# Mixer memory re-laid so that one mixer's inputs load while another runs; RWKV shift on unpadded rows

**Trace summary.** How to read it: one execution, slowest core, us unless ns; L and a number is a source line. 1 busy time by engine, 2 the same in 40 slices (tenths; PEclk the granted TensorE clock), 3 DMA queues, 4 the chain that set the end, 5 groups by cost and what they waited for, 6 DMA issues and landing times.

```text
span 2302.9 us, 39740 instructions
## 1 busy us (share of the span) xinstructions
PE 2155.7 (94%) x15845; PEld 2089.1 (91%) x15845; DVE 779.5 (34%) x1152; ACT 749.6 (33%) x876; POOL 1315.5 (57%) x552
## 2 busy tenths in 40 slices
PE   6989899998889999999989889999999999999996
PEld 6988899887788999899989779999999999999995
DVE  4363434445553322344765551111100011111333
ACT  4342343342432222143323333333333333333331
POOL 5554564444664444356666446666666666666663
PEclk9998999998999999899999879999999999999998
DMA  5643554336453333246664324444455444444452
GB/s 199 192 156 107 191 174 137 119 123 178 146 156 106 124 109 110 83 131 207 223 228 148 110 84 150 149 147 153 139 148 147 156 150 146 146 148 148 143 149 90
DMA packets 137377, 336.71 MB, mean 146 GB/s; under 512 B 35253, under 2 KB 64285, under 8 KB 136642
## 3 DMA queue, kind: packets, MB, share of 16 engines
q1 hardware_dynamic: 120194, 310.56, 43.6%
q10 hardware_dynamic: 17088, 24.77, 3.0%
HBM read 311.41 MB, written 23.88 MB: 146 GB/s over the span
## 4 chain that ended last, share of the span: by engine, by line
PE 40%; issue 38%; POOL 20%; DVE 1%; POOLq 1%; ACT 0%; DVEq 0%
POOL w_lo L1362 20%; PE bank L1380 13%; PE bank L1381 13%; PE bank L1382 13%; DVE mix L1831 0%; DVE xres L1834 0%; POOLq L1357 0%; POOLq L1361 0%; DVE rstd L1700 0%; DVE term L1810 0%; DVE term L1807 0%; DVE a_lo L1813 0%; POOLq L1362 0%; ACT a_hi L1666 0%; PE bank L1393 0%
## 5 line engine op out<-in xcount | busy, mean ns | idle before, releaser
L1362 POOL TENSOR_TENSOR w_lo<-w_raw,w_hi 128x1024 fp32r<-128x1024 f32 (+1 forms) x548 | 1315.3, 2408 | 954.1 <-ACT w_hi L1621 484.2
L1380 PE MATMUL bank<-x_hi,w_hi 128*128 128x320 f32 x3360 | 1071.0, 319 | 80.6 <-POOL w_lo L1362 63.9
L1381 PE MATMUL bank<-x_lo,w_hi 128*128 128x320 f32 x3360 | 1053.1, 313 | 0.0
L1382 PE MATMUL bank<-x_hi,w_lo 128*128 128x320 f32 x3360 | 1052.5, 313 | 0.0
L1380 PEld LDWEIGHTS bank<-x_hi,w_hi 128*128 128x128 f32 x3360 | 644.3, 192 | 101.6 <-issue 59.2
L1381 PEld LDWEIGHTS bank<-x_lo,w_hi 128*128 128x128 f32 x3360 | 645.2, 192 | 1.5 <-issue 0.2
L1382 PEld LDWEIGHTS bank<-x_hi,w_lo 128*128 128x128 f32 x3360 | 644.5, 192 | 0.0
L1554 ACT ACTIVATE w_hi<-w_raw 128x1024 fp32r<-128x1024 f32 (+1 forms) x353 | 365.9, 1038 | 471.2 <-PE bank L1382 393.9
L1621 ACT ACTIVATE w_hi<-w_raw 128x1024 fp32r<-128x1024 f32 x188 | 196.8, 1056 | 314.6 <-PE bank L1382 137.2
L1380 PE MATMUL bank<-a_hi,w_hi 128*128 128x320 f32 x704 | 217.6, 309 | 5.2 <-DVE a_lo L1813 5.2
L1382 PE MATMUL bank<-a_hi,w_lo 128*128 128x320 f32 x704 | 217.4, 309 | 0.0
(11 more groups left out here) (322 smaller groups left out, 1473.2 us busy)
## 6 DMA issues: line engine op xcount, KB each, us to landing
w_raw<-in_w_f SPq DMA_DIRECT2D x212, 512.0 KB, 4.2
w_raw<-in_w_fi SPq DMA_DIRECT2D x176, 512.0 KB, 3.8
w_raw<-in_w_fo SPq DMA_DIRECT2D x64, 512.0 KB, 3.5
front_scratch<-ev ACTq DMA_DIRECT2D x106, 160.0 KB, 2.7
w_raw<-in_w_br SPq DMA_DIRECT2D x32, 512.0 KB, 6.2
w_raw<-in_w_o SPq DMA_DIRECT2D x32, 512.0 KB, 3.8
arena<-front_scratch SPq DMA_DIRECT2D x21, 640.0 KB, 4.6
w_raw<-in_w_fo SPq DMA_DIRECT2D x32, 384.0 KB, 3.2
```

What stands on the lines that cost most here:

```text
L1362: nc.gpsimd.tensor_tensor(w_lo[:, q % RING, 0:n], w_raw[:, q % RING, 0:n], w_hi[:, q % RING, 0:n].bitcast(F32), ALU.subtract).then_inc(S(" ...
L1380: pe.matmul(out, wh, hi[:, k0 + k, :], start=first and k == 0, stop=False)
L1381: pe.matmul(out, wh, lo[:, k0 + k, :], start=False, stop=False)
L1382: mm = pe.matmul(out, wl, hi[:, k0 + k, :], start=False, stop=last and k == tiles - 1)
```

**Starting point.**

- time, median of 3 runs: 2307.23 us (2304.6 to 2311.66)
- the profiled execution: time, span: 2304.69 us, 2302.9 us
- TensorE matmuls (PE) busy: 2155.7 us (94%)
- VectorE, ScalarE, GpSimd busy: 779.5, 749.6, 1315.5 us
- mean granted TensorE clock: 0.967
- DMA packets, those under 512 B: 137377, 35253
- TensorE's waits for `w_lo` from GpSimd, whole span: 63.9 us, 18 times, longest 17.2
- the same, 100 to 220 us: 8.4 us, 3 times
- the same, 500 to 600 us: 15.2 us, 4 times, longest 10.7
- SyncE queue's waits for the sum into the mLSTM state (L1117): 77.2 us, 4 times
- VectorE's waits for transfers in mix_in (L1153, L1156): 5.9, 6.6 and 7.3 us

**Reference program.**

```python
def _causal_conv(x, buf, w, b):
    T = x.shape[1]
    xp = jnp.concatenate([buf.astype(x.dtype), x], axis=1)
    y = b + w[0] * xp[:, 0:T]
    for j in range(1, CONV_W):
        y = y + w[j] * xp[:, j:j + T]
    return y, xp[:, T:]

def _rwkv7_branch(z, shift_buf, S0, p):
    zf = z.astype(F32)
    Bx, T, _ = zf.shape
    prev = jnp.concatenate([shift_buf.astype(F32)[:, None], zf[:, :-1]], axis=1)
    zs = zf + (prev - zf) * p['rwkv_mu'].astype(F32)
    r, k, v, wd, ad, gd = _split(zs, (RW_W, RW_W, RW_W, RW_DECAY_R, RW_A_R, RW_G_R))
...
def _layer(x, lru_buf, lru_h, rw_shift, rw_S, ml_buf, ml_C, ml_n, ml_m, p, is_start):
    hn = _rmsnorm(x, p['norm_pre_mix'])
    z = jnp.einsum('btd,dp->btp', hn, p['w_in'])
    (z_lx, z_lg, z_gu, z_gv, z_rw, z_mx, z_mv, z_mo, z_mi, z_mf, z_gate) = _split(z, PROJ_SIZES)
    y_a, lru_buf, lru_h = _rglru_branch(z_lx, z_lg, lru_buf, lru_h, p, is_start)
    y_b, gm_v = _gmlp_branch(z_gu, z_gv, p)
    y_c, rw_shift, rw_S = _rwkv7_branch(z_rw, rw_shift, rw_S, p)
    y_d, ml_buf, ml_C, ml_n, ml_m = _mlstm_branch(z_mx, z_mv, z_mo, z_mi, z_mf, ml_buf, ml_C, ml_n, ml_m, p)
    br = jnp.stack([y_a, y_b, y_c, y_d], axis=2).astype(dt)
...
```

**Patch.** The arena's views are moved: gMLP's lie at its end, mLSTM's state and work tiles behind the small mLSTM inputs, and the RWKV features r, k and v at a place that the mLSTM stage leaves free. Loads are moved earlier in SyncE's order: gMLP's into the RG-LRU stage, most of mLSTM's into the gMLP stage, r, k and v into the mLSTM head loop. The convolution's sample tokens come in one transfer and are copied into the padded rows by VectorE. RWKV's shift works on rows without padding, in place, and each of its features comes in one transfer; the order is low, gd, k, r, v. Three counts of fill pieces change.

```diff
-        vb = Views()
+        vb = Views(at=ARENA - 6208)
         b_u = vb.take(C4, T)
         b_v = vb.take(C4, T)
         b_q = vb.take(C4, T)
         b_std = vb.take(T)
-        b_tok = vb.take(3, MIX)
+        b_tok = arena[:, 2 * C4 * PAD3 + C4 * T:2 * C4 * PAD3 + C4 * T + 3 * MIX].rearrange("p (a b) -> p a b", a=3)
...
-        d_C = vd.take(NS, P)
...
+        d_rc = vd.take(NROWC, parts=4)
+        assert vd.at <= ARENA - 6208
+        d_C = vd.take(NS, P)
...
-        c_zp = vc.take(4, PAD1)
-        c_d96 = arena[0:96, vc.at:vc.at + PAD1]
-        c_d = vc.take(4, PAD1)
-        c_gdp = vc.take(PAD1, parts=96)
-        c_lowp = vc.take(PAD1, parts=64)
-        vc.take(42)
-
-        vh = Views(limit=vc.at)
+        vh = Views(limit=13 * 256)
         (h_N, h_Q, h_F, h_ak, h_rb, h_rk, h_T, h_P2, h_Q2, h_E, h_btok, h_ktok, h_vtok) = [
             vh.take(4, 64) for _ in range(13)]
-        c_r, c_k, c_v, c_w, c_a, c_kk, c_t, c_rk = [vc.take(4, T) for _ in range(8)]
+        c_d = vc.take(4, T)
+        c_d96 = arena[0:96, 0:T]
+        vc.at = vh.limit
+        c_w, c_a, c_kk, c_t, c_rk = [vc.take(4, T) for _ in range(5)]
         c_gd = vc.take(T, parts=96)
...
+        assert vc.at >= vd.at
         c_sh = vc.take(12, NS)
         c_shlow = vc.take(NS, parts=64)
         c_shgd = vc.take(NS, parts=96)
+        c_r, c_k, c_v = [vc.take(4, T) for _ in range(3)]
...
-            fill("C_kk", 6)
+            fill("C_kk", 4)
...
-            fill("C_scaled", 14)
+            fill("C_scaled", 17)
...
-        def padded(sp, dst, src, pad, sem):
-
-            sp.dma_start(dst[:, pad:pad + TP], src[:, 0:TP]).then_inc(sem, 16)
-            sp.dma_start(dst[:, pad + TP:].rearrange("p (b e) -> p b e", b=NS)[:, :, pad:],
-                         src[:, TP:T].rearrange("p (b e) -> p b e", b=NS)).then_inc(sem, 16)
-
-        def padded4(sp, dst, name, pad, sem):
+        def padded(sp, dst, samples, name, sem):
 
             stored(sp, ZB[name] + 3)
-            sp.dma_start(dst[:, :, pad:pad + TP], whole(name)[:, :, 0:TP]).then_inc(sem, 16)
-            for c in range(C4):
-                sp.dma_start(dst[:, c, pad + TP:].rearrange("p (b e) -> p b e", b=NS)[:, :, pad:],
-                             zD[ZB[name] + c][:, TP:T].rearrange("p (b e) -> p b e", b=NS)).then_inc(sem, 16)
+            sp.dma_start(dst[:, :, 3:3 + TP], whole(name)[:, :, 0:TP]).then_inc(sem, 16)
+            sp.dma_start(samples, whole(name)[:, :, TP:T]).then_inc(sem, 16)
 
         def whole(name):
             return zD[ZB[name]:ZB[name] + 4].rearrange("c p t -> p c t")
@@ -704,22 +695,20 @@
             sp.dma_start(a_h0, a["lru_h"]).then_inc(S("A_in"), 16)
             sp.dma_start(a_wa, a["lru_wa"]).then_inc(S("A_weights_in"), 16)
             sp.dma_start(a_wx, a["lru_wx"]).then_inc(S("A_weights_in"), 16)
-            padded4(sp, a_cin, "lx", 3, S("A_in"))
+            padded(sp, a_cin, a_xc[:, :, 0:64], "lx", S("A_in"))
             stored(sp, ZB["lg"] + 3)
             sp.dma_start(a_gz, whole("lg")).then_inc(S("A_gz_in"), 16)
 
-            after("A_tail")
-            sp.wait_ge(S("y_lo0"), C4)
+            stored(sp, ZB["gv"] + 3)
+            sp.dma_start(b_v, whole("gv")).then_inc(S("B_v_in"), 16)
             stored(sp, ZB["gu"] + 3)
-            sp.dma_start(b_v, whole("gv")).then_inc(S("B_v_in"), 16)
             sp.dma_start(b_u, whole("gu")).then_inc(S("B_u_in"), 16)
             sp.dma_start(b_ws, a["ws"]).then_inc(S("B_ws_in"), 16)
             sp.dma_start(b_wss, a["wss"]).then_inc(S("B_ws_in"), 16)
             sp.dma_start(b_bias, a["gbias"]).then_inc(S("B_bias_in"), 16)
 
-            after("B_s", 3)
-            sp.wait_ge(S("y_lo1"), C4)
-            sp.wait_ge(S("B_out"), 16)
+            after("A_tail")
+            sp.wait_ge(S("y_lo0"), C4)
             low = zD[ZB["low"]]
             stored(sp, ZB["low"])
             sp.dma_start(d_rows[:, 0, :], low[64:68, :]).then_inc(S("D_rows_in"), 16)
@@ -729,14 +718,26 @@
             sp.dma_start(d_m0b, a["ml_mb"]).then_inc(S("D_rows_in"), 16)
             sp.dma_start(d_n, a["ml_n"]).then_inc(S("D_n_in"), 16)
             sp.dma_start(d_st, a["ml_st"]).then_inc(S("D_in"), 16)
-            padded4(sp, d_cin, "mx", 3, S("D_in"))
             sp.dma_start(d_wq, a["ml_wq"][0]).then_inc(S("D_wq_in"), 16)
             sp.dma_start(d_wk, a["ml_wk"][0]).then_inc(S("D_wq_in"), 16)
+            padded(sp, d_cin, d_c[:, :, 0:64], "mx", S("D_in"))
+
+            after("B_s", 3)
+            sp.wait_ge(S("y_lo1"), C4)
+            sp.wait_ge(S("B_out"), 16)
             sp.dma_start(d_C, a["ml_C"][:, 0]).then_inc(S("D_C_in"), 16)
+            sp.dma_start(c_sh, a["rw_sh"]).then_inc(S("C_sh_in"), 16)
+            sp.dma_start(c_shlow, a["rw_low"]).then_inc(S("C_sh_in"), 16)
+            sp.dma_start(c_shgd, a["rw_gd"]).then_inc(S("C_sh_in"), 16)
             stored(sp, ZB["mo"] + 3)
             sp.dma_start(d_v, whole("mv")).then_inc(S("D_v_in"), 16)
             sp.dma_start(d_o, whole("mo")).then_inc(S("D_o_in"), 16)
+            features = {0: ("r", c_r), 1: ("k", c_k), 2: ("v", c_v)}
             for h in range(4):
+                if h in features:
+                    name, dst = features[h]
+                    stored(sp, ZB[name] + 3)
+                    sp.dma_start(dst, whole(name)).then_inc(S(f"C_{name}_in"), 16)
                 if h < 3:
                     after("D_ktok", h)
                     for name in ("D_q", "D_k", "D_ktok"):
@@ -756,21 +757,12 @@
             sp.wait_ge(S("y_lo3"), C4)
             was_read(sp, "D_Cp", 3)
             sp.wait_ge(S("D_out"), 128)
-            padded4(sp, c_zp, "r", 1, S("C_z_in"))
+            sp.dma_start(c_low, zD[ZB["low"]][0:64, :]).then_inc(S("C_low_in"), 16)
             stored(sp, ZB["gd"])
-            padded(sp, c_lowp, zD[ZB["low"]][0:64], 1, S("C_z_in"))
-            padded(sp, c_gdp, zD[ZB["gd"]][0:96], 1, S("C_z_in"))
-            sp.dma_start(c_sh, a["rw_sh"]).then_inc(S("C_sh_in"), 16)
-            sp.dma_start(c_shlow, a["rw_low"]).then_inc(S("C_sh_in"), 16)
-            sp.dma_start(c_shgd, a["rw_gd"]).then_inc(S("C_sh_in"), 16)
+            sp.dma_start(c_gd, zD[ZB["gd"]][0:96, :]).then_inc(S("C_gd_in"), 16)
             sp.dma_start(c_lora, a["rw_lora"]).then_inc(S("C_lora_in"), 16)
             sp.dma_start(c_g2, a["rw_g2"]).then_inc(S("C_lora_in"), 16)
             sp.dma_start(c_Ss, a["rw_S"]).then_inc(S("C_Ss_in"), 16)
-            for name, n in (("k", 2), ("v", 4)):
-                part[sp](at["C_low"] - 5 + n + AFTER)
-                sp.wait_ge(S("C_mixed"), n)
-                sp.wait_ge(S("C_mixed_low"), 4)
-                padded4(sp, c_zp, name, 1, S("C_z_in"))
...
-            upto(act, "C_low", 3)
-            act.wait_ge(S("C_mixed_low"), 4)
+            upto(act, "C_low", 6)
+            act.wait_ge(S("C_mixed_low"), 1)
             act.wait_ge(S("C_lora_in"), 32)
             sc.activation(c_low[0:32, :], c_low[0:32, :], ACT.Tanh).then_inc(S("C_low"), 1)
+            act.wait_ge(S("C_mixed_gd"), 1)
             sc.activation(c_gd, c_gd, ACT.Sigmoid).then_inc(S("C_low"), 1)
...
-            def conv_pads(cin, st, out):
+            def conv_pads(cin, new, st, out):
                 link(v.memset(cin[:, :, 0:3], 0.0))
                 samples = cin[:, :, 3 + TP:].rearrange("p c (b e) -> p c b e", b=NS)
                 link(v.tensor_copy(samples[:, :, :, 0:3], st))
+                link(v.tensor_copy(samples[:, :, :, 3:], new.rearrange("p c (b e) -> p c b e", b=NS)))
...
-            def mix_in(zp, d, out, mu, shift_out, parts, heads, name, n):
-
-                so = shift_out
-                link(v.tensor_copy(so[:, :, 0:1], zp[:, :, TP:TP + 1]))
-                link(v.tensor_copy(so[:, :, 1:], seq9(zp)[:, :, :, LS]))
-                dd = d[:, :, 0:PAD1 - 1]
-                link(tt(dd, zp[:, :, 0:PAD1 - 1], zp[:, :, 1:PAD1], ALU.subtract)); sync()
-                link(tt(dd, dd, bc(mu, 2, PAD1 - 1), ALU.mult)); sync()
-                tt(out[:, :, 0:TP], d[:, :, 0:TP], zp[:, :, 1:1 + TP], ALU.add).then_inc(S(name), 1)
-                dz = d[:, :, TP + 1:TP + 1 + 9 * NS].rearrange("p c (b e) -> p c b e", b=NS)[:, :, :, 0:LS]
-                tt(out[:, :, TP:T].rearrange("p c (b e) -> p c b e", b=NS), dz, seq9(zp)[:, :, :, 1:],
-                   ALU.add).then_inc(S(name), 1)
-                dve.wait_ge(S(name), n)
-
             seq_starts = lambda x: x[:, :, TP:T].rearrange("p c (b e) -> p c b e", b=NS)[:, :, :, 0]
+            seq_ends = lambda x: x[:, :, TP:T].rearrange("p c (b e) -> p c b e", b=NS)[:, :, :, LS - 1]
             chunk_starts = lambda x: x[:, :, 0:TP].rearrange("p c (b e) -> p c b e", b=4)[:, :, :, 0]
+
+            def mix_in(z, d, mu, state, shift_out, name):
+
+                link(v.tensor_copy(shift_out[:, :, 0:1], z[:, :, TP - 1:TP]))
+                link(v.tensor_copy(shift_out[:, :, 1:], seq_ends(z)))
```

(80 more changed lines are left out.)

**After the run.** Run time stayed within half a per cent, down by 0.17%.

The changed kernel takes 2303.31 us (median of 14 runs, 2300.38 to 2307.13); the kernel before, run beside it, takes 2307.61 us (14 runs). The ratio is 0.9983 with a 95% interval of 0.9975 to 0.9991: faster by about 4 us, where 32 were forecast.

The account below looks back on a forecast made before the run. TensorE, busy 2155.7 of 2302.9 us, was taken to bound the kernel, so only its idle time and lowered clock could move. 17 + 8 + 3 + 8 - 4 = 32 us off gave 2275 us, range 2257 to 2294 us.

Parts of the forecast that it names:

- The late r, k and v as the cause of TensorE's 10.8 us wait: Ahead of the RWKV chunks: loading r, k, v earlier removes this wait and the 6.6 us of late weights, 17 us together.
- The 6.6 us of late weights near 620 us: Ahead of the RWKV chunks: padded transfers and their waits for mixing hold the weight queue; counted within the 17 us.
- 8 us from gMLP's and the mLSTM rows' earlier loads: Before the RWKV stage: waits of 4.6 us (mLSTM rows) and 3.5 us (gMLP's gelu) go, inputs loading one mixer ahead.
- 3 us around the first padded load: Of the 8.4 us of late weights around the first padded load, 3 us are taken off.
- The 10.7 us wait inside the mLSTM stage left out of the sum: Inside the mLSTM heads: the waits there, this one included, were forecast to stay.
- 8 us of clock: Lower clock after idle time in four 20 us windows loses 15 us of work; 8 us counted as regained.
- 4 us of new waits: Cost of changed fills, earlier loads sharing the weight queue and two copies into the convolution's padded rows: 4 us.
- The danger named on the slow side: Early loads behind stored-projection waits hold the weight queue: three new 10 us waits, about 2315 us; chance of slower 0.03.

**Why the prediction was wrong.**

**The main cause.** The forecast was 32 us faster, and 4 us came. The change is worth some 11 us without its new counts of fill pieces (pieces of projection that TensorE does between the steps of a mixer), and the one piece more that they put ahead of the RWKV chunks takes 5 to 8 us of that back. With the old counts the changed kernel takes 2296.3 us (ratio 0.9953 of before), with its own 2303.3 us (0.9983), and the kernel before with nothing but the new counts takes 2312.7 us (1.0033). The rest of the forecast gain was read from waits that the loads don't set; for the largest of them a run shows it, for the others the timelines.

**The late r, k and v as the cause of TensorE's 10.8 us wait: wrong, and the step that failed.** The prediction took VectorE's 20 us of waits for transfers and TensorE's later wait for the scaled factors as one chain. Between them VectorE idled from 621 to 660 us but for evacuations, which are placed ahead of its next step. The transfers' waits went from 19.8 to 1.8 us, and the wait ahead of the chunks became 11.7 us. With VectorE's chain begun four pieces of projection earlier and the loads as late as ever, the kernel before lost the whole wait and took 2294.0 us beside 2307.0 (0.9933): more than the whole change brought. With that done, the changed kernel took 2296.0 us, so no gain of the change is seen on top of it.

The granted clock was 0.74 in the 20 us with that wait, a mean of stretches at 1.2 and at 2.4 GHz, and 1.00 (2.4 GHz) there in the run in which the wait is gone. By the Trainium skill, "TensorE: Matmul & The Clock Gate", "Part 1: The HAM clock gate", the throttled state is the default and activity releases it; the traces agree.

**The 6.6 us of late weights near 620 us (TensorE's waits for `w_lo`) as held up by padded transfers: wrong.** They stay at 6.2 us with the padded transfers gone. ScalarE, which splits the weights, stood 12 us at a block that VectorE had not evacuated, as VectorE was in a chain with an 8.15 us reciprocal. The queue that loads weights was not what was waited for. This is read from the timelines; no run moved that block.

**8 us from gMLP's and the mLSTM rows' earlier loads: wrong.** The waits were 3.5 and 4.6 us and are 3.5 and 4.7 us. For the mLSTM's rows, VectorE begins the last part of its small operations right behind an evacuation, at 263.0 us before and 256.2 us after, and is done 9.2 and 9.3 us later, whenever the rows were loaded; VectorE's own wait of 3.1 us for one of their loads went, and TensorE's stayed. The gelu of gMLP begins right behind a block's store, with a table load of 1.28 us, at 183.4 and 182.0 us. Both steps are placed in the count of pieces, as the RWKV chain is. That the waits would go if the steps were placed earlier was not tried here.

**3 us around the first padded load: as forecast.** Late weights from 100 to 220 us fell from 8.4 to 5.7 us. No run shows which of the changed loads did it.

**The 10.7 us wait inside the mLSTM stage left out of the sum: wrong the other way.** It was put down to the mLSTM heads, and is the first RWKV load's: 11.5 us of issuing padded and other loads stood ahead of the next weights, and 2.8 us in the changed kernel. Late weights from 500 to 600 us fell from 15.2 to 4.6 us, the largest fall of a wait in the change. With r, k and v put back behind the mLSTM, each in one unpadded transfer, they were 11.5 us with only 5.2 us of issuing ahead, as the weights took 13.1 us from issue to landing (8.8 in the changed kernel). So moving r, k and v out of the way did more at that spot than unpadding them; the time was 2305.9 us (0.9990, 0.9979 to 1.0002). Over the whole kernel it is not so: from the kernel before with the new counts (2312.7 us) to this one, both with 27 pieces, 6.7 us by the medians go with the unpadded and fewer transfers and the earlier loads of the other mixers, which were not run apart, and 2.6 us more with the early r, k and v, a difference that the intervals leave open.

SyncE's queue stood 77.2 us before and 78.3 us after, in four waits, for the sum into the mLSTM's state, and issued no weights meanwhile. By the Trainium skill, "DMA: Bandwidth & Descriptors", section "Anatomy of one DMA — SWDGE (gpsimd) path", any wait on a semaphore is done by the issuing sequencer before a transfer is dispatched; the trace agrees for this queue.

**8 us of clock: nothing came.** The mean granted clock was 0.967 and is 0.965, and the changed kernel's runs alone spread from 0.962 to 0.967. The clock was to follow the waits, and the waits stayed; TensorE's idle time fell by 6.9 us and its busy time grew by 5.2 us.

**4 us of new waits: the item was named and mis-sized.** The new counts alone cost the kernel before 0.33%, 7.6 us (6.1 us by the medians), of which 6 us lie in the chunks' stage, from its first to its last 64x64 matmul (252.0 us instead of 246.1). It is their sum of 27 for 26: with 16 instead of 17 in the last count the stage is 246.1 us again and the changed kernel takes 2298.0 us (0.9961).

**The danger named on the slow side** was new holds of the weight queue by the early loads. The queue did stand longer for stored blocks, 58.6 us instead of 20.9 from 100 to 700 us, and less for the ends of mixers and for RWKV's mixing, 11.3 us instead of 35.4. TensorE did not pay for it: late weights in that stretch fell from 32.8 to 17.0 us.

**What to carry to other kernels.**

Before an upstream wait is added to a downstream one, look between them in the timeline: an engine that idles in between, here 39 us, has absorbed the first, and what its next step is placed behind is the thing to move. Where engines share an order by counts of pieces, a wait can be removed by moving a step in the count, at no cost in transfers, and a count that changes by one can shift a periodic task against a periodic stage: try such counts by themselves. When weights arrive late, follow the whole relay, from the queue's issue to the transfer, the split and what stands ahead of the split, as two waits of the same name here had two causes.

**What the runs showed of the hardware that was not expected.**

- A reciprocal of 128x1280 f32 on VectorE took 8.15 us, a multiply of that shape 1.49 us: 5.5 times as long. Two of them lie in the chains that delay the evacuations and TensorE. The Trainium skill, "VectorE: DVE Perf Modes", section "First, the fixed hardware budget", has the reciprocal as an iterative divide with a repeat count of 8; the trace agrees in that the reciprocal is the slower one, 5.5 times for the whole instruction.
- SyncE's queue took 3.85 us to issue four padded transfers of 32 KB (L690), 0.96 us each, and 0.46 to 0.47 us for one of the unpadded ones of the changed kernel.
- The changed kernel's 21056 packets fewer, all of them under 512 B, did not by themselves bring the weights in time behind the mLSTM: with r, k and v late the kernel has the same 14197 small packets as the changed one, and still 11.5 us of late weights there.
